# Another order of the pieces on all five engines in a one-layer hybrid decoder step (pooling mixer, RWKV-7, MLP) on eight cores

**Trace summary.** How to read it: one execution, slowest core, us unless ns; L and a number is a source line. 1 busy time by engine, 2 the same in 40 slices (tenths; PEclk the granted TensorE clock), 3 DMA queues, 4 the chain that set the end, 5 groups by cost and what they waited for, 6 DMA issues and landing times.

```text
span 1008.8 us, 28803 instructions; the slowest of 8 cores (998.8 to 1008.8 us)
## 1 busy us (share of the span) xinstructions
PE 916.4 (91%) x11824; PEld 533.4 (53%) x11824; DVE 631.4 (63%) x1306; ACT 542.4 (54%) x1100; POOL 177.9 (18%) x247
## 2 busy tenths in 40 slices
PE   2589888999899999997889899999999999999997
PEld 1347666766666666674545444444444444444443
DVE  3776999998989979898736443334333253333457
ACT  3678979787867978876547222321223122413235
POOL 0321625333453353233100000000000000000000
PEclk9899999999999999999889999999999999999999
DMA  8773122220420231104545732212214112100114
GB/s 245 217 219 95 51 75 91 65 86 13 147 78 23 76 118 55 47 27 168 190 147 188 242 119 84 84 58 89 84 35 150 47 63 84 63 1 22 66 63 187
DMA packets 38315, 99.94 MB, mean 99 GB/s; under 512 B 5372, under 2 KB 15514, under 8 KB 38170
## 3 DMA queue, kind: packets, MB, share of 16 engines
q1 hardware_dynamic: 38186, 98.11, 30.4%
HBM read 78.71 MB, written 19.85 MB: 98 GB/s over the span
## 4 chain that ended last, share of the span: by engine, by line
PE 62%; DVE 12%; DMA 9%; issue 8%; ACT 6%; POOL 1%; SPq 1%; DVEq 0%; ACTq 0%; POOLq 0%
PE ps L1096 22%; PE ps L1076 21%; PE ps L877 5%; PE ps L1057 3%; DMA stgm<-w_down 3%; DMA stgw<-w_in 2%; DMA stgm<-w_up 1%; DMA stgp<-pool_w 1%; PE ps L834 1%; DVE QB L1245 1%; PE ps L970 1%; PE ps L958 1%; PE ps L951 1%; DVE T L1268 1%; ACT TMP L1463 1%
## 5 line engine op out<-in xcount | busy, mean ns | idle before, releaser
L1096 PE MATMUL ps<-WDN,actT 128*128 128x512 bf16 x1024 | 229.1, 381 | 3.6 <-ACT WDN L1431 3.6
L1076 PE MATMUL ps<-H2T,WUP 128*128 128x512 bf16 x1024 | 230.9, 381 | 0.0
L1533 ACT ACTIVATE rl<-ps 128x512 bf16<-128x512 f32 x128 | 74.8, 595 | 260.1 <-PE ps L1076 137.3
L1096 PEld LDWEIGHTS ps<-WDN,actT 128*128 128x128 bf16 x1024 | 100.3, 98 | 124.8 <-issue 6.0
L1076 PEld LDWEIGHTS ps<-H2T,WUP 128*128 128x128 bf16 x1024 | 99.6, 98 | 118.7 <-issue 2.2
L1300 DVE TENSOR_TENSOR actT<-rl 128x512 bf16<-128x512 bf16 x128 | 52.3, 422 | 156.0 <-PE ps L1096 108.2
L1314 DVE SCALAR_TENSOR_TENSOR X<-ps,rs,X 128x512 f32<-128x512 f32 x128 | 93.3, 748 | 89.2 <-PE ps L1096 89.2
L877 PE MATMUL ps<-hT,WIN 128*128 128x257 bf16 x896 | 122.0, 285 | 14.9 <-DVE hT L1153 5.3
L877 PEld LDWEIGHTS ps<-hT,WIN 128*128 128x128 bf16 x896 | 86.4, 101 | 41.3 <-issue 11.4
L1463 ACT ACTIVATE TMP<-ps,pder 128x256 f32<-128x256 f32 x112 | 52.6, 475 | 35.3 <-PE ps L877 34.7
L1245 DVE TENSOR_TENSOR QB<-ps,QB 128x512 bf16<-128x512 f32 x80 | 54.6, 683 | 24.3 <-PE ps L970 24.0
(11 more groups left out here) (262 smaller groups left out, 1611.7 us busy)
## 6 DMA issues: line engine op xcount, KB each, us to landing
stgm<-w_up SPq DMA_DIRECT2D x32, 512.0 KB, 3.8
stgm<-w_down SPq DMA_DIRECT2D x32, 512.0 KB, 4.1
stgw<-w_in SPq DMA_DIRECT2D x9, 1024.0 KB, 11.4
xin<-x SPq DMA_DIRECT2D x16, 512.0 KB, 5.1
xo<-x SPq DMA_DIRECT2D x16, 512.0 KB, 4.4
x<-xo SPq DMA_DIRECT2D x16, 512.0 KB, 5.3
X<-x SPq DMA_DIRECT2D x16, 512.0 KB, 6.4
y<-X SPq DMA_DIRECT2D x16, 512.0 KB, 2.6
```

The source lines that it names most:

```text
L1076: o = pe.matmul(pb[:, :], lhsT=WUP[fb % 2][:, c, fc * 128:(fc + 1) * 128], rhs=H2T[g][:, c, :], start=(c == 0), stop=(c == 7))
L1096: o = pe.matmul(pb[:, :], lhsT=actT[:, fc, k * 128:(k + 1) * 128], rhs=WDN[fb % 2][:, fc, dh * 512:(dh + 1) * 512], start=(fc == 0), stop= ...
L1533: act.activation(out=rl[o % 2][:, :], in_=PS[B.bank(p)][:, :], func=AF.Relu)._wait_ge(*PE_UP.at(o, "p")).then_inc(ACT_UP.sem, 1)
```

**Old kernel.**

| | before |
|---|---|
| device time, median of 3 runs | 1012.62 us |
| lowest to highest | 1011.12 to 1013.62 us |
| the profiled execution | 1010.4 us |
| its span, slowest core (core 1) | 1008.8 us |
| spans of the eight cores | 998.8 to 1008.8 us |
| TensorE matmul busy | 916.4 us (91%) |
| VectorE, ScalarE, GpSimd busy | 631.4, 542.4, 177.9 us |
| granted TensorE clock, mean of core 1 | 0.979 |

**Task.**

```python
def _layer(x, S0, shift_prev, pool_buf, pos0, ...):
    h = _rmsnorm(x, norm1_g)
    proj = h @ w_in                                   # 1024 -> 512 (pooling) + 1792 (RWKV)
    pool_out, new_pool = _pool_mixer(proj[..., :POOL_W], pool_buf, pos0, pool_w, pool_scale)
    rwkv_out, new_S, new_shift = _rwkv7_mixer(proj[..., POOL_W:], shift_prev, S0, ...)
    mix = jnp.concatenate([pool_out, rwkv_out], axis=-1).astype(x.dtype) @ w_out
    x = x + mix.astype(x.dtype)
    h2 = _rmsnorm(x, norm2_g)
    x = x + (jnp.square(jax.nn.relu(h2 @ w_up)) @ w_down).astype(x.dtype)
    return x, new_S, new_shift, new_pool

# inside _rwkv7_mixer, for each token:
    sa = jnp.einsum('bhvk,bhk->bhv', S, aa_t)
    S = S * w_t[:, :, None, :] + sa[..., None] * bb_t[:, :, None, :] + v_t[..., None] * k_t[:, :, None, :]
    y_t = jnp.einsum('bhvk,bhk->bhv', S, r_t)
```

**Change tried.** The five strings in `RUN` are replaced. Each engine runs the same pieces as before, the same number of each kind and each kind in its own order; how the kinds are interleaved differs on every engine, from the first pieces to the last. As TensorE's order deals out the PSUM banks, pieces may get other banks, and their waits for a free bank go to other pieces. The code of the pieces, the transfers and the buffers are as they were.

```diff
--- before.py
+++ after.py
@@ -457,59 +457,58 @@
         RUN = {
             "SP": """
-    norm*2 s_tok wo norm wo*2 s_kk u s_tok*4 norm u*3 s_tr s_pool wo*3 norm wo s_st2 wo norm*2 out u s_st2 norm u s_st2 u out norm s_st2 out s_st2 out u norm out u norm*2 s_st2 norm u out
-    u s_st2 norm u out u out norm out u s_st2 norm u out s_gn out plt w0 u out xl w0 xl w0 xl w0 xl w0 xl w0 xl w0*2 out w0 xl w0 xl w0 xl w0 out w0 xl w0 out w0 out xl*3 lw*2 fin w0 xl*2
-    lw xl lw*22 gf lw*23 y*17
+    norm*2 s_tok wo norm wo u wo s_tok s_kk s_tok*3 norm s_tr s_pool u wo*2 u*2 wo norm*2 s_st2 wo s_st2 wo out u*2 out norm s_st2 norm out s_st2 u*2 s_st2 norm*2 out*2 u*2 out norm*2
+    s_st2 u*2 s_st2 norm out*3 norm s_gn u*2 s_st2 norm out*2 u plt norm w0 u out w0 xl w0 xl w0 xl w0 xl w0 xl w0 out w0 xl w0*2 xl w0 xl w0*2 xl w0*2 out*2 xl out w0 lw xl lw gf xl*2 lw
+    xl lw*5 xl lw xl lw*3 fin lw*36 y*17
             """,
             "PE": """
-    norm*2 ts*2 sig ts*5 sig ts kk ts sig kk sig ts*3 kk ts*2 u*2 s_norm kk s_tok*3 tr norm s_tok amat norm band neu s_tok x neu ts*2 neu s_tr u*2 neu s_pool sig ts sig neu s_lora ts sig
...
-    neu kk out ts*2 neu x gvar ts neu ts*3 amat kk ts sa neu ts*2 m gbn neu ts x tr sa plt gfin kk m neu out neu kk neu*2 gvar x mixp sa amat gfin neu m neu s_out x gbn h2 sa neu m neu out
-    neu*2 tr amat x h2 gvar gbn tr sa h2 m h2 neu x neu sa gfin up out h2 neu m neu up neu up gvar neu x up h2 sa ups up m gbn h2 x sa h2 m gfin gvar up out gfin up*2 h2 fin out up*2 h2*2
-    dn*2 h2*2 dn*2 up*2 h2 up*2 h2 up*2 h2 dn*3 up*6 dn h2 up*3 dn up dn*2 up*2 dn up*6 dn*2 up*2 dn*2 up*2 ups up*2 dn up dn up dn up dn up*5 dn up dn*2 up dn up dns up*5 dn up dn up dn
...
+    norm*2 ts*2 sig ts*2 sig ts*3 kk sig ts kk ts*3 sig ts s_norm ts*2 kk s_tok*2 u kk s_tok u amat s_tok norm tr norm band ts*2 neu s_tok u x neu s_tr ts neu s_pool u sig ts sig neu ts
...
+    sig gfin kk neu ts m out ts*2 band neu gvar tr ts*3 neu x kk amat sa ts*3 neu ts m neu plt kk neu x gfin neu sa kk out m mixp neu gvar x gbn neu amat gbn sa neu m neu gfin s_out neu x
+    out gbn sa neu m neu h2 gvar tr gfin neu tr x amat h2 neu sa h2 neu m h2 out up neu x up sa gbn neu m h2 neu up gvar up x neu h2 up sa h2 up m h2 x up sa gfin h2 m ups gvar gfin out
+    up*3 out dn*3 h2 up*3 h2*2 dn dns up h2 up*2 dn fin up h2 dn up dn up*2 h2 up dn ups up h2 up h2 up dn up*2 dn*2 up dn up*7 dn*2 up*2 dn*2 up*5 dn*4 up*8 dn up dn up*2 dn*2 up*4 dn
...
             """,
             "DVE": """
-    wi norm*2 wi wl ts*2 wi lora wi ts wl ts cum ts*3 wi cum ts neu pre wi ts pre wi*2 cum ts*3 wi cum ts*2 wo s_norm pre*2 norm tr wo amat norm neu wo ts lora s_tr ts neu s_z s_pool neu
...
-    rs ts cum neu ts pre ts neu ts gvar ts amat ts*2 neu pre cum ts m ts neu gbn ts tr plt gfin pre w0 m neu out neu cum neu w0 neu pre neu gvar amat gfin w0 neu m s_out w0 neu m gbn neu
-    w0 out neu h2 neu tr w0 amat h2 w0 tr gvar m h2 gbn h2 w0 gfin neu*3 out m h2 neu w0 neu*2 gvar up*3 w0 h2 up m gbn h2 w0 h2 gfin gvar m rs up*2 w0 gfin out w0 fin h2 out up*2 h2*2 ups
...
-    y*2 dn y dn y*2
+    wi wl norm*2 wi ts lora wi ts wi ts cum ts wl ts wi ts cum ts wi ts pre wi ts*2 pre ts wi ts s_norm wi ts cum ts cum pre wo pre neu wo amat wo norm tr norm ts lora ts neu s_tr s_pool
...
+    ts out ts neu ts neu pre tr ts cum ts neu ts amat gvar ts pre ts cum ts neu ts m neu plt cum neu gfin w0 pre out m neu w0 neu pre neu amat gvar gbn w0 gbn gfin neu*2 w0 m s_out w0 neu
+    out neu m gbn w0 h2 neu tr gvar neu tr w0 amat gfin neu h2 rs h2 w0 neu h2 m out up neu*2 gbn m up neu w0 h2 w0 up w0*2 neu h2 w0 gvar up*2 m h2*2 gfin up gvar h2 gfin m out up*2 dn w0
...
+    up*6 ups up*2 dn*2 dns up ups dn up*4 dn up*3 dn*3 up*2 dn dns up w0 up*5 y dn xs dn up y up*2 y dn*2 up*5 y dn y dn y up y dn up dn up*2 y*3 up*4 y dn y*2 dn y*2 dn*2 y*2
             """,
             "ACT": """
-    norm*2 ts*2 lora ts sig ts*2 kk ts*2 sig cum ts kk sig ts cum sig ts*2 kk ts cum ts*2 s_norm u kk u cum s_tok norm s_tok tr s_tok norm s_tok neu band neu ts s_tok x ts neu lora s_z u*2
...
-    sig neu sig kk sig cum gsq neu ts*2 neu gvar ts w0 ts neu kk x ts*2 cum ts neu sa ts*2 out neu ts x tr w0 kk sa cum neu kk gsq neu out neu cum gvar neu x mixp sa neu h2 neu x s_out w0
-    sa w0*2 neu h2 gsq neu*2 tr h2 out x w0 gvar sa neu h2 tr neu x h2*2 w0*2 up neu sa neu*2 gsq neu w0 up gvar x w0 up h2 up sa ups h2 w0 x sa up gsq out gvar w0 h2 up h2 w0 up*2 out h2
-    w0 out w0 up h2*2 up h2 up h2 up*2 h2 up*5 h2 up*3 neu up*4 cd*2 up cd up*2 cd up*2 cd up cd up*2 cd up*3 cd up*4 ups up*9 cd up*10 cd up*2 cd up cd up*4 cd*4 up*6 ups up*9 cd up cd
...
+    norm*2 ts*2 lora ts sig ts sig ts*2 kk ts cum kk sig ts*3 cum s_norm ts*2 sig ts*2 kk cum kk s_tok*2 cum u s_tok norm*2 u s_tok band tr ts*2 lora neu u s_tok neu ts neu x s_z u sig ts
...
+    s_out sa neu gsq neu h2 gvar w0 neu tr x tr out h2 neu sa h2 neu h2*2 up w0 neu x sa up neu w0 neu gsq gvar up w0 h2 x h2 up sa up w0 h2 x sa up w0 gsq gvar w0 up out h2 w0 up out up*2
+    ups w0 h2 out h2 up*2 h2 up*2 h2 up*3 h2*2 up cd up*2 ups up h2 cd up cd up*5 cd up*3 neu cd up cd up*3 cd up*2 cd up*15 cd up*5 cd*3 up*4 cd*2 up*3 cd up cd up*25 cd*3 up cd up ups
...
             """,
             "POOL": """
-    kk pre kk pre kk pre kk pre amat kk pre amat kk m pre s_st1 kk pre kk m pre amat m kk m pre kk amat s_st1 pre m kk pre kk m pre amat m s_st1 kk m pre kk pre amat kk m s_st1 pre m kk
...
+    kk pre kk pre kk pre kk pre amat kk pre m kk amat pre s_st1 kk pre kk pre amat m kk m s_st1 m pre kk amat pre kk pre m kk pre amat s_st1 m*2 kk m pre kk pre amat kk s_st1 pre kk m*2
...
             """,
         }
```

More of the change, by code:

```diff
@@ L467, in build_program @@
-                neu sig m sig out kk neu sig x ts*2 neu ts sig amat kk ts neu tr mixp gvar ts*3 neu sa kk ts m gfin neu x ts sa neu gbn m neu out kk ts norm*2 neu gvar u x amat ts sa neu ts u gfin tr
-                ts*2 m neu sig x neu gbn sig ts sa neu sig m neu sig out kk ts gvar x neu band ts*2 sa amat kk ts*4 neu m neu ts x neu mixp gfin neu sa gbn kk m gvar neu out ts neu norm kk norm tr u
-                ts*2 x amat u ts neu tr sa ts s_pmix m neu sig gbn band x sig gfin sig*2 sa neu m kk neu out neu ts*2 neu ts gvar ts*2 amat kk ts neu x tr sa gbn ts m ts neu x ts neu mixp sa kk gfin
@@ L470, in build_program @@
-                neu m out neu norm ts x gvar norm neu kk ts sa u ts u amat ts neu ts tr m gbn band neu x sig gfin sig sa neu m sig*2 out gvar ts*2 neu kk neu x amat ts*2 neu ts neu kk tr sa ts gbn ts
-                neu m gfin x ts neu sa ts kk mixp m kk ts neu out norm gvar norm neu x ts neu ts u sa amat m neu u ts tr band neu x gbn sa sig gfin ts m neu sig*3 neu x kk neu out ts gvar ts neu ts*3
-                sa amat kk ts*2 tr m ts neu mixp x neu gfin ts sa kk neu ts m neu norm kk out gvar neu norm u neu x amat sa u ts tr gbn ts neu m ts x band neu sig gbn sa ts sig s_yT neu sig*2 gfin m
@@ L476, in build_program @@
-                up dn up*5 dn up*2 dn up dn*2 up*5 dn*2 ups up*4 dn*2 up*4 dn*2 dns up*2 dn*2 up*6 dn*3 ups up*2 dn up*8 dn*3 up*2 dn up*2 dns up*2 dn up*2 dn*3 up*6 dns dn up*2 xs dn up*2 dn*2 up*6
-                dn up dn*3 up*5 dn*4
+                norm*2 ts*2 sig ts*2 sig ts*3 kk sig ts kk ts*3 sig ts s_norm ts*2 kk s_tok*2 u kk s_tok u amat s_tok norm tr norm band ts*2 neu s_tok u x neu s_tr ts neu s_pool u sig ts sig neu ts
+                neu s_lora sig ts neu kk sa tr ts*2 sig ts m amat kk ts*2 x neu sa mixp neu ts m kk ts neu ts norm x gbn band neu gvar norm u kk neu u gbn ts amat mixp neu*2 sa tr band ts m neu sig
@@ new lines, in build_program @@
+                gfin ts x neu ts sig neu sa sig out kk m ts*2 neu sig ts neu ts x amat kk neu gvar tr mixp ts*3 neu sa ts m neu x kk sa gfin ts neu m out kk ts neu norm*2 x neu gvar u*2 amat ts sa neu
+                ts gbn ts tr m gbn ts neu x sig neu sa gfin sig neu sig m sig gvar neu out neu kk ts*2 x ts sa band amat m neu kk ts*4 x ts neu gbn sa neu ts neu kk gfin neu out ts neu norm m mixp
+                gvar tr kk norm u x u s_pmix ts sa amat ts neu m tr ts gbn ts neu sig x band gfin neu sa sig kk out sig ts m neu ts*2 x neu ts gvar neu sig amat sa neu ts kk tr ts gbn neu ts m ts*2 x
@@ new lines, in build_program @@
+                neu mixp gfin neu sa kk out ts m neu norm*2 gvar kk ts u ts x neu ts amat ts sa neu u sig m neu sig tr gbn band x sig gfin sig sa neu m out gvar ts*2 neu kk neu ts neu x ts amat neu sa
+                kk ts*4 m neu x ts*2 kk sa gfin mixp m neu out norm kk gbn neu norm gvar neu ts u tr ts*2 neu x amat sa sig m neu sig x tr u gfin sa neu m band gbn neu ts neu x sig*2 neu out kk ts*2
+                neu gvar ts*2 sa ts kk tr ts*2 m ts*2 amat x neu kk neu gfin ts sa neu kk neu m norm out neu u norm gvar amat x mixp neu ts*2 sa neu u tr m ts gbn sig x neu gbn ts sig*2 sa neu s_yT
@@ L478, in build_program @@
```

(56 more changed lines are left out.)

3 lines of the change are left out of this document (removed).

**Estimate beforehand.** Only TensorE's idle time and low-clock time could move, nearly all ahead of 560 us. Gains of 1.5 us each in first pool, second pool and middle, a bit lost elsewhere, made 4 us from 1012.6: 1008.6 us, range 999 to 1017.

**Effect.** Change in run time: -1.4%.

The new order is faster. In six runs of each the time went from 1011.62 us (1008.09 to 1013.62) to 997.59 us (993.28 to 998.57): a ratio of 0.9864, 95% interval 0.9843 to 0.9885. In the profiled execution the slowest core went from 1008.8 to 996.8 us, and the mean of the eight cores from 1003.6 to 993.2.

The account below looks back on a forecast made before the run.

Parts of the forecast that it names:

- Almost nothing to win behind 560 us: From about 560 us TensorE always has work; a new order wins at most a fraction of a microsecond in the tail.
- the first pool: 40 to 60 us, TensorE busy 10.97 of 20 us at low clock; shorter waits for Rb and z12b gain 1.5 us.
- the middle: Between the pools, TensorE idling in small pieces, some 30 us by 450; gain 1.5 us, VectorE some 90% busy.
- the second pool: 450 to 500 us and the 50 us behind, single-buffer chain of MLP weight loads; earlier issue and prompt conversion gain 1.5 us.
- a held conversion: Single-buffer chain held behind busy VectorE: one microsecond on six of sixteen loads makes 1018 us; chance of slower 0.28.

**Why the prediction was wrong.**

It forecast the right side, but 4 us (1008.6 us, range 999 to 1017), and the kernel took 997.59 us against 1011.62, a ratio of 0.9864 (0.9843 to 0.9885): 14 us, below the range.

**The main cause.** The gain is made at the handover from the token mixer to the MLP, between the first up-projection matmul and the first down-projection matmul. Two things hold the latter: the row of sixteen weight loads through one staging buffer, each converted by VectorE or ScalarE before the next is issued, and TensorE's own list of pieces ahead of it. In the mean of the cores the stretch between these two matmuls went from 53.9 to 40.7 us; TensorE's idle time in it went from 9.4 to 2.7 us and what it lost to a granted clock below 1.00 from 2.7 to 0.0, of which 0.9 lay in idle time already counted. Together that is 8.5 us, against 10.4 us by which the mean core ended sooner; the other 4.7 us of the shorter stretch are work that moved out of it, and its two sides grew by 2.2 and 1.3 us. Two hybrids show it: the old order of the first 450 us with the new one behind it kept the gain (0.9896, 0.9861 to 0.9931), the new order of the first 450 us with the old one behind it had none (1.0008, 0.9991 to 1.0025).

**"Almost nothing to win behind 560 us": right to about a microsecond.** From the first down-projection matmul to the end it took 448.4 us before and 449.7 after, with 0.7 and 1.1 us of TensorE's idle time in it, and 447.0 to 451.0 us in the six experiments. So what is saved ahead of that matmul arrives at the end almost whole.

**1.5 us in the first pool (40 to 60 us) and 1.5 us in the middle: not there.** The mark at 450 us, a small copy just ahead of the first weight load, moved by 0.7 us (451.0 to 450.3), with 64.0 and 64.2 us of idle time ahead of it, and 9.0 and 9.2 us lost to the clock. The waits named for the first pool, those for the tiles Rb and z12b, did get shorter, and others took their place: on the core of the forecast they were 4.7 and 4.1 us before, 4.0 and 2.5 after, but TensorE waited 9.9 us instead of 5.3 for the tile hT, and 3.0 and 2.2 us anew for RN and AS.

**1.5 us in the second pool (450 us to the first down-projection matmul): the step that failed.** The prediction had the right place and half of the mechanism, the row of single-buffer loads and conversions, and it named a held conversion as the way to a slower kernel, though behind a busy VectorE. It mis-sized the term: it put 1.5 us where 8.5 us were won, of the 11.2 us that the kernel before spent there from first up to first down-projection matmul on idle time and lost clock. (From 450 us to the first up matmul almost nothing was won: idle time went from 10.2 to 9.7 us, lost clock stayed at 3.2.) It priced the row as loads of 4 to 8 us one behind the other. The trace of before shows, on the core that it was read from, one conversion 13.8 us behind the one ahead of it, because ScalarE, and not VectorE, stood idle for 7.10 us in front of a result that TensorE gave late: TensorE had stopped for 3.78 us and then worked at half clock. In the kernel after those two conversions lie 5.1 us apart in the mean of the cores, 8.4 us less than the 13.5 before; another 3.5 us went in the rest of the row, 3.0 of them as shorter loads (4.2 us each, from issue to conversion, instead of 4.7), for which no run shows the reason. And the prediction left out the second thing that holds the first down-projection matmul, TensorE's own list.

**How large the sensitivity is.** In the new kernel a delay of only the w_down conversions on ScalarE (4.3 us at the second of them) took back all of the gain, 1.0007 (0.9987 to 1.0028) of the time before: it grew to 12.5 us at the last conversion, as the loads of the MLP's input X stood behind the weight loads in SyncE's list and ScalarE's copies behind X.

**But the row is not the cause alone.** With the old order and only the row freed, so that its last conversion came at 542.0 us as in the new kernel (542.2), the time stayed, 0.9990 (0.9970 to 1.0011): TensorE's own list then ended 7.8 to 9.8 us behind the row. Three moves in that list on top (one piece of the matrix inverse ahead of an up-projection group, two transposes behind the first down projections) gave 0.9995 (0.9974 to 1.0016). So the gain needs both, the row on time and other lists around it: the new lists with a late row gave nothing, and the old ones with an early row gave nothing. That in these lists it is TensorE's stop and the half clock behind it that count is argued from the traces (8.1 us idle and 2.8 us lost to the clock remained where only the row was freed, 2.7 and 0.0 in the new kernel). No run took out the stop alone, which move of the new order removes it was not isolated, and TensorE's new list with the old lists of the others was not tried.

**Idle time or clock.** The granted clock rose in the one stretch that counts, from 0.94 to 1.00 on core 1. Over the whole way to the first down-projection matmul the clock gave back at most 14.9 − 12.4 = 2.5 us, idle time 83.6 − 76.6 = 7.0: most of the gain is idle time.

**What to carry to other kernels.**

In a kernel of several in-order engine lists, look for the handover between two stages where one short supply (here sixteen loads through one buffer) gates the next stage, and read it item by item: the largest gap between two items, and the engine that stood in front of it, told more here than busy shares by 50 us. Behind the point from which the bottleneck engine is always at work, little but the time of that point counts; measure it on every core, and price an order by it. And when a row is freed, look at once at what would be second: here TensorE's own list was 8 to 10 us behind, and freeing the row alone gave nothing.

**What the runs showed of the hardware.**

TensorE stopped in the middle of a group of sixteen like matmuls, where no semaphore stands: 2.7 to 4.7 us on all eight cores of the kernel before, with the w_down and x loads running (DMA share 0.55 in the stretch on core 1). Counted along TensorE's list in program order, its stops that the profile puts down to "issue" (longer than 0.9 us) lie in this region mostly at the same places whatever the order of pieces: at about the 8137th and 8887th matmul before, at the 8136th, 8386th and 8511th after, that is at multiples of 125 matmuls from each other, each matmul with its weight load; not every such place shows a stop. The three orders of TensorE that have the old pieces around that place keep the stop at the 8887th (2.4 to 5.7 us on every core, in five kernels). In the kernel after, where an up-projection group of 1.9 us lies within the 125 matmuls ahead of that place, no core shows a stop there.

The Trainium skill, Runtime: NRT & Kernel Launch, section Instruction fetch mechanics, says that an engine's instruction memory is refilled in blocks of 256 instructions by a DMA queue of its own, the cost being mostly hidden. By that rule the trace agrees on the spacing (125 matmuls and their weight loads are 250 instructions, the few others uncounted), and it differs on the cost: here it was 2.7 to 4.7 us at one place. That the fetch is what TensorE waited for is inferred from the places alone; no run isolated it.

The granted clock fell during the stop or within 1 us of its end on seven of the eight cores of the kernel before. On core 1 it fell 1.7 us into the stop and was 0.50 from 518 to 522 us, the lower of the two levels (1.2 and 2.4 GHz): the next eight 128x512 matmuls took 3.60 us instead of 1.89. On core 2, which had the shortest stop (2.7 us), it stayed at 1.00.
